# Attention scores and value products of a hybrid decoder block: from zero-padded 128-row matmuls to half-array matmuls issued a block at a time

## Chip, cores and metric

The kernel runs on the eight cores of one Trainium2 chip. The metric is device time in microseconds of the slowest core, as the median over executions. Every core computes one eighth of the tokens and talks to no other core.

## What is computed

The reference is a decoder trunk of two layers on an input of 2 x 8192 x 1024 floats. Cut to what matters here:

```python
for l in range(2):
    x = x + 0.5 * swiglu_1(rms_norm(x))           # 1024 -> 2816 -> 1024
    z = rms_norm(x) @ w_in[l]                     # 1536 columns, cut up among three mixers
    A = sliding_window_attention(q, k, v, sinks)  # 8 query heads, 2 key/value heads, 64 wide, window 128
    B = chunked_spatial_gating(u, v)              # 4 heads: u * (tril(W_s) @ norm(v) + b), chunks of 128
    C = multiscale_pool(p)                        # causal means over 2, 4, 8, 16 tokens, per-group linear
    x = x + concat(A, B, C) @ w_out[l]
    x = x + 0.5 * swiglu_2(rms_norm(x))
out = rms_norm(x)
```

In attention each block of 128 queries sees 256 keys (its own block and the one before), through a band mask and with one learned sink per head in the softmax.

## The kernel before, in words

**Tiling.** A core owns 2048 tokens and recomputes 256 tokens ahead of them: 18 blocks of 128. Activations lie transposed, features on partitions: X (fp32 residual), H (bf16 output of a norm, then of a mixer), aT (hidden of a feed-forward net). The blocks are cut into two halves (the cut is after block 9 in layer 0, after block 10 in layer 1). While the mixer of one half runs, the feed-forward net (FFN) of the other half fills the matrix engine. That gives four mixer stretches: two per layer.

**Matmuls.** Every matmul has a 128 x 128 stationary operand, and a moving operand of 128 to 512 columns. FFN gate and up projections are `s_H,s_FW` groups of 8, the way down is `s_aT,s_FW` in groups of 5 or 6. FFN work uses tiles of 384 tokens in one half and of up to 512 in the other.

**PSUM.** Eight banks: four in pool `pF` (FFN) and four in pool `pG` (everything else). A bank is held from the first write to the last read, and banks of a pool are given out in the order in which the program creates their handles.

**Attention.** `unit` works on one block, one key/value head `ty` and one pair of query heads `gi`: four units a block, 33 blocks, 132 units. A unit is: two score matmuls (256 columns each, L469 with `s_KP,s_QT`); on DVE a masked copy (L828), a maximum (L833) and three operations on a few columns; exponentials on ACT (L839, L841); a sum and a reciprocal on DVE (L843, L844); a scaling on POOL (L845); a transposing DMA on SP's queue (L848); two mask products on POOL (L850). A key/value head is 64 wide, so that its keys fill only half of the 128 rows. `KP` therefore holds each key twice, once per head, with zeros in the other head's rows, and the full 128-row product of Q and KP gives one head's scores. `VP` holds the values in the same way, with zeros in the other head's 64 columns. `pv` makes the value products of two units at once, four matmuls that add up into one bank (`s_PTs,s_VP`). `gmlp` makes four gating products of 128 columns (`s_WT,s_GVN`), of whose 128 output rows only 64 are kept, by two DVE additions on 64 partitions (L872), and POOL multiplies by u (L880).

**Pipeline in program order.** The mixer issues scores unit by unit; the projections that the attention does not need (`fills`) are dealt out two per unit over the first `NFRONT` = 6 units; a pair's value product comes `SKEW` = 2 pairs after its scores. Then comes the output projection (`s_H,s_MW`, DVE adds it to X in L892), and the norm of the next FFN.

**Norm.** `norm_tile` takes 256 or 384 tokens: squares on ACT (L527), sums over the eight feature groups on POOL (L546, L550, L553), one or a few matmuls with a matrix of ones (`s_sqb,s_onesm`), a square root on ACT (L558), a reciprocal on DVE (L560), and eight products on DVE that write H (L570). An FFN tile's first group of 8 matmuls reads all eight.

**The order on the chip.** No engine picks its work at run time. `Prog.schedule`, a list scheduler on the host, goes through the tasks with estimated durations (`t_mm`, `t_dve`, `t_act`, `t_pool`), gives each engine the task that can start first (on PE and SP, mixer and norm tasks before FFN tasks that could start at the same moment), and writes one fixed order per engine. The chip runs these orders with semaphores between engines. So whatever changes a task's size or estimated duration can move any other.

Of the kernel before, what the change touches and what calls it, by code (L numbers as in the profile page):

```python
# [1114 lines left out]
```

How the kernel before makes its waits and increments, by code:

```python
            def run(ename, e):  # L298
                for waits, t in plan[ename]:
                    for k, v in waits:
                        if isinstance(k, tuple):
                            e.wait_ge(dsem[k[1]], v)
                        else:
                            e.wait_ge(esem[k], v)
                    n = len(t.instrs)
                    for j, f in enumerate(t.instrs):
                        ins = f(e)
                        if t.sem is not None:
                            ins.then_inc(dsem[t.sem], 16)
                        elif j == n - 1:
                            ins.then_inc(esem[ename], 1)
# [17 lines left out]
            @block.sync  # L329
            def _(e):
                run("sp", e)
                for t in finals:
                    e.wait_ge(dsem[t.sem], t.val)
```

## Time and profile before

| | us |
|---|---|
| median of 3 runs | 2390.56 (2390.24 to 2392.16) |
| profiled execution: span of the slowest core (core 5) | 2389.9 |
| span of the quickest core (core 2) | 2377.9 |
| PE busy | 2330.7 (98%) |
| PE weight loads busy (beside the matmuls) | 1307.3 (55%) |
| DVE busy | 1395.2 (58%) |
| ACT busy | 771.3 (32%) |
| POOL busy | 762.5 (32%) |
| PE in the chain that ended last | 90% |

The profile gives no time of its own for the execution beyond that span; the median of the runs is 0.7 us above it. PE is the matrix engine, DVE the vector engine, ACT the scalar engine, POOL the general-purpose engine, SP the queue that issues DMAs. A matmul's recorded length is longer than the time after which the next can follow, so matmuls are priced here by the distance from start to start.

### The profile page before, as it was taken

What the parts mean: (1) busy time and instruction counts of PE and PEld (TensorE: products, weight loads), DVE (VectorE), ACT (ScalarE), POOL (GpSimd) and SP (SyncE); (2) the same over time, 40 slices, a digit from 0 to 9 for tenths busy, and PEclk for the clock granted to TensorE, in tenths of its full rate; (3) what the DMA queues carried; (4) which work ended last, traced back from release to release, by engine and by line L of the source; (5) the groups of instructions that cost most, each with busy time, mean ns of one, the idle gap of its engine ahead of it and who ended that gap; (6) DMA issues with size and microseconds to landing.
All of it is one profiled execution on the core that took longest, in us unless ns stands there. A gap on an engine that the chain in (4) does not pass through costs nothing.

```text
span 2389.9 us, 43159 instructions; the slowest of 8 cores (2377.9 to 2389.9 us)
## 1 busy us (share of the span) xinstructions
PE 2330.7 (98%) x13592; PEld 1307.3 (55%) x13592; DVE 1395.2 (58%) x2817; ACT 771.3 (32%) x1743; POOL 762.5 (32%) x1062
## 2 busy tenths in 40 slices
PE   6999999999999999999999999999999999999997
PEld 3566666655555445566665666554454644544444
DVE  5633366867556785733346333758867478576335
ACT  4311255323255333411123111453333633242113
POOL 1300124653224563300022001336633256432111
PEclk9999999999999999999999999999999999999999
DMA  8544434444435444444434344445444444347443
GB/s 213 98 69 69 67 64 75 70 65 80 67 65 86 78 77 78 73 73 65 71 60 72 63 67 67 72 83 84 76 79 75 78 82 77 64 76 150 78 78 93
DMA packets 111581, 189.76 MB, mean 79 GB/s; under 512 B 44288, under 2 KB 78208, under 8 KB 110720
## 3 DMA queue, kind: packets, MB, share of 16 engines
q0 software_dynamic: 66640, 159.93, 42.2%
q1 hardware_dynamic: 44720, 27.08, 4.3%
q8 instruction: 115, 1.88, 0.3%
q14 instruction: 106, 0.87, 0.1%
HBM read 329.83 MB, written 8.39 MB: 142 GB/s over the span
## 4 chain that ended last, share of the span: by engine, by line
PE 90%; DVE 3%; issue 2%; DMA 2%; POOL 2%; ACT 1%; DVEq 0%; POOLq 0%; ACTq 0%; SPq 0%
PE PS L469 90%; DMA s_PTs<-s_Pm 1%; DMA s_FW<-wgu 1%; POOL s_accb L550 1%; POOL s_PTs L850 0%; DMA s_X<-xT 0%; DVE s_smb L835 0%; DVE s_dT L790 0%; DVE s_smb L843 0%; DVE s_X L624 0%; ACT s_sqb L527 0%; ACT s_Eb L839 0%; DVE s_X L570 0%; DVE PS L828 0%; DVE s_stm L608 0%
## 5 line engine op out<-in xcount | busy, mean ns | idle before, releaser
L469 PE MATMUL PS<-s_H,s_FW 128*128 128x384 bf16 (+1 forms) x7040 | 1329.5, 348 | 7.3 <-DMA s_FW<-wgu 5.1
L469 PEld LDWEIGHTS PS<-s_H,s_FW 128*128 128x128 bf16 x7040 | 688.0, 98 | 594.0 <-issue 14.3
L469 PE MATMUL PS<-s_aT,s_FW 128*128 128x384 bf16 (+3 forms) x3600 | 668.8, 344 | 4.8 <-DVE s_X L624 2.5
L611 DVE TENSOR_TENSOR s_aT<-s_stm,PS 128x384 bf16<-128x384 f32 (+1 forms) x440 | 266.3, 606 | 494.4 <-PE PS L469 476.8
L469 PEld LDWEIGHTS PS<-s_aT,s_FW 128*128 128x128 bf16 x3600 | 349.0, 98 | 293.0 <-issue 12.5
L624 DVE SCALAR_TENSOR_TENSOR s_X<-PS,s_X 128x384 f32<-128x384 f32 (+3 forms) x656 | 388.0, 597 | 185.4 <-PE PS L469 183.3
L603 ACT ACTIVATE s_stm<-PS 128x384 f32<-128x384 f32 (+1 forms) x242 | 123.4, 510 | 698.5 <-PE PS L469 693.8
L640 POOL DMA_DIRECT2D s_FW<-wdn x128 | 93.6, 731 | 542.1 <-PE PS L469 539.8
L469 PE MATMUL PS<-s_H,s_MW 128*128 128x384 bf16 (+2 forms) x1632 | 254.4, 313 | 0.0
L632 POOL DMA_DIRECT2D s_FW<-wgu x176 | 98.8, 561 | 478.8 <-PE PS L469 457.2
L527 ACT ACTIVATE s_sqb<-s_X 128x768 bf16<-128x768 f32 (+2 forms) x172 | 132.4, 789 | 248.9 <-DVE s_X L624 118.5
L469 PEld LDWEIGHTS PS<-s_H,s_MW 128*128 128x128 bf16 x1632 | 159.0, 98 | 88.0 <-issue 0.8
L606 ACT ACTIVATE s_stm<-PS 128x512 f32<-128x512 f32 (+1 forms) x198 | 111.1, 562 | 264.5 <-PE PS L469 241.1
L850 POOL TENSOR_TENSOR s_PTs<-s_PTs,s_masks 128x256 bf16<-128x256 bf16 x264 | 170.9, 670 | 28.1 <-DMA s_PTs<-s_Pm 27.6
L608 DVE SCALAR_TENSOR_TENSOR s_stm<-s_stm,PS 128x512 f32<-128x512 f32 (+1 forms) x198 | 126.5, 639 | 82.4 <-ACT s_stm L606 80.7
L570 DVE SCALAR_TENSOR_TENSOR s_H<-s_X,s_cvec,PS 128x384 bf16<-128x384 f32 (+1 forms) x288 | 168.5, 588 | 9.7 <-DVE PS L560 0.5
L550 POOL TENSOR_TENSOR s_accb<-s_accb,s_sqb 128x768 f32<-128x768 f32 (+1 forms) x72 | 112.4, 1561 | 90.7 <-ACT s_sqb L527 76.8
L839 ACT ACTIVATE s_Eb<-PS,s_smb 128x128 f32<-128x128 f32 x264 | 94.6, 366 | 132.1 <-DVE s_smb L837 84.8
L845 POOL TENSOR_TENSOR s_Pm<-s_Eb,s_smb 128x256 bf16<-128x256 f32 x132 | 80.4, 613 | 124.7 <-DVE s_smb L844 35.5
L560 DVE RECIPROCAL PS<-PS 128x384 f32<-128x384 f32 (+2 forms) x43 | 102.2, 2376 | 20.8 <-ACT PS L558 20.7
L828 DVE COPY_PREDICATED PS<-s_masks,PS 128x256 f32<-128x256 uint16 x132 | 53.7, 423 | 64.4 <-PE PS L469 64.0
L546 POOL TENSOR_TENSOR s_accb<-s_sqb 128x768 f32<-128x768 bf16 (+1 forms) x36 | 55.8, 1551 | 110.2 <-ACT s_sqb L527 109.9
(76 smaller groups left out, 1221.4 us busy)
## 6 DMA issues: line engine op xcount, KB each, us to landing
s_FW<-wgu POOLq DMA_DIRECT2D x176, 512.0 KB, 5.8
s_FW<-wdn POOLq DMA_DIRECT2D x64, 384.0 KB, 5.0
s_FW<-wdn POOLq DMA_DIRECT2D x64, 320.0 KB, 4.5
s_MW<-win POOLq DMA_DIRECT2D x24, 512.0 KB, 6.1
s_MW<-wout POOLq DMA_DIRECT2D x16, 512.0 KB, 6.2
s_X<-xT SPq DMA_DIRECT2D x5, 1536.0 KB, 19.1
out<-s_X SPq DMA_DIRECT2D x6, 768.0 KB, 3.9
out<-s_X SPq DMA_DIRECT2D x6, 512.0 KB, 4.7
```

The costliest lines, as they stand in the source:

```text
L469: return lambda e: e.matmul(out(), lhsT=lhsT(), rhs=rhs(), start=start, stop=stop)
L527: P.add("act", [lambda e, : e.activation(out=sqb[:, q.i, :, 0:NT].rearrange("p k (b t) -> p b k t", t=128), in_=X[:, b0:b1, 2 * i:2 * i + ...
L550: P.add("pool", [lambda e, q=q: e.tensor_tensor(out=lane(accb), in0=lane(accb), in1=lane(sqb[:, q.i, :, :]), op=ALU.add)], t_pool(2 * NT), ...
L560: P.add("dve", [lambda e: e.reciprocal(out=gb(h)[:, 0:NT], in_=gb(h)[:, 0:NT])], 0.15 + NT / 160.0, wr=[h], cls=cls)
L570: P.add("dve", [lambda e, k=k: e.scalar_tensor_tensor(out=dst(k), in0=xs(b0, b1, k), scalar=cv(gcol + k), in1=tv(gb(h)[:, 0:NT]), op0=ALU. ...
L603: P.add("act", [lambda e: e.activation(out=stm[:, s.i, 0:NT], in_=fb(g)[:, 0:NT], func=AF.Silu)], t_act(NT), rd=[g], wr=[s], func="silu")
L606: P.add("act", [lambda e: e.activation(out=stm[:, s.i, 0:NT], in_=fb(g)[:, 0:NT], func=AF.Tanh, scale=0.5)], t_act(NT), rd=[g], wr=[s], fu ...
L608: P.add("dve", [lambda e: e.scalar_tensor_tensor(out=stm[:, s.i, 0:NT], in0=stm[:, s.i, 0:NT], scalar=1.0, in1=fb(g)[:, 0:NT], op0=ALU.add ...
L611: P.add("dve", [lambda e: e.tensor_tensor(out=aT[:, j, l0:l1], in0=stm[:, s.i, 0:NT], in1=fb(u)[:, 0:NT], op=ALU.mult)], t_dve(NT), rd=[s, ...
L624: P.add("dve", [lambda e: e.scalar_tensor_tensor(out=xs(a0, a1, d), in0=tv(fb(o)[:, 0:NT]), scalar=0.5 if mode == "silu" else 0.25, in1=xs ...
L632: t = P.add("pool", [lambda e: e.dma_start(out=FW[:, w.i, :], in_=wgu_d[fid, c])], 1.0, wr=[w], sem="ring", nbytes=128 * 4096, lag=0.5, af ...
L850: P.add("pool", [lambda e, kb=kb: e.tensor_tensor(out=PTs[:, pt.i, 2 * kb:2 * kb + 2, :], in0=PTs[:, pt.i, 2:4, :], in1=wide(256 + kb * 12 ...
```

## The change

Keys and values are stored without zeros. A block's eight score matmuls (both heads, all four query pairs) become one PE task: each uses 64 rows of the array, the upper and the lower half in turn, and the task opens all four banks of `pG`. The four units of the block then follow without matmuls of their own. A block's eight value matmuls and four gating matmuls become one PE task as well: each writes 64 output rows, column halves in turn, into two banks. It is issued one block late, behind the next block's four units and eight fills. The two bias additions on 64 partitions become one on 128. `Prog.schedule` is told that such a task takes 0.15 us plus half the time of its matmuls. The startup zeroing of KP and VP goes, a copy between halves becomes two POOL copies instead of three, one ACT copy instead of two brings in keys, one DVE copy instead of two brings in values.

```diff
-NFRONT = 6
 FILLS = 2
-SKEW = 2
+GROUPS = ((0, 1),)
...
-        KP = sb("KP", [128, 2, HT + 128], BF16)
-        VP = sb("VP", [128, 10, 2, 128], BF16)
+        KP = sb("KP", [128, HT + 128], BF16)
+        VP = sb("VP", [128, 10, 128], BF16)
...
-            def unit(b, ty, gi, pt):
+            def scores(b, gis):
                 q0, q1 = (b - ob0) * 128, (b - ob0 + 1) * 128
                 k0, k1 = (b - base - 1) * 128, (b - base + 1) * 128
-                s, E, pm, sm = pG.new(), pE.new(), pPm.new(), psm.new()
+                ss = {(gi, ty): pG.new() for gi in gis for ty in range(2)}
+                rq = rs(rQ, *[(2 * gi + i, b - base) for gi in gis for i in range(2)])
+                P.add("pe", [mm(lambda gi=gi, ty=ty, i=i: gb(ss[gi, ty])[:, i * 256:(i + 1) * 256],
+                                lambda gi=gi, ty=ty, i=i: QT[ty * 64:(ty + 1) * 64, 2 * gi + i, q0:q1],
+                                lambda ty=ty: KP[ty * 64:(ty + 1) * 64, k0:k1], True, True)
+                             for gi in gis for i in range(2) for ty in range(2)],
+                      0.15 + t_mm(*[256] * (2 * len(gis))), rd=rq + rs(rKP, b - base - 1, b - base), wr=list(ss.values()))
+                return ss
+
+            def unit(b, ty, gi, pt, s):
+                E, pm, sm = pE.new(), pPm.new(), psm.new()
...
-                P.add("pe", [mm(lambda i=i: gb(s)[:, i * 256:(i + 1) * 256], lambda i=i: QT[:, 2 * gi + i, q0:q1],
-                                lambda: KP[:, ty, k0:k1], True, True) for i in range(2)],
-                      t_mm(256, 256), rd=rs(rQ, (2 * gi, b - base), (2 * gi + 1, b - base)) + rs(rKP, b - base - 1, b - base), wr=[s])
...
+            def pv(b, pts):
                 q0, q1 = (b - ob0) * 128, (b - ob0 + 1) * 128
...
+                o, g, tg = pG.new(), pG.new(), ptg.new()
+                ins = [mm(lambda gi=gi, ty=ty: gb(o)[ty * 64:(ty + 1) * 64, gi * 256:(gi + 1) * 256],
+                          lambda ty=ty, kb=kb: VP[:, b - base - 1 + kb, ty * 64:(ty + 1) * 64],
+                          lambda gi=gi, ty=ty, kb=kb: PTs[:, pts[gi, ty].i, 2 * kb:2 * kb + 2, :].rearrange("p i q -> p (i q)"),
+                          kb == 0, kb == 1) for gi in range(2) for kb in range(2) for ty in range(2)]
+                ins += [mm(lambda h=h: gb(g)[(h % 2) * 64:(h % 2 + 1) * 64, (h // 2) * 128:(h // 2 + 1) * 128],
+                           lambda h=h: GVN[:, b - ob0, h * 64:(h + 1) * 64],
+                           lambda h=h: WT[:, h * 128:(h + 1) * 128], True, True) for h in range(4)]
+                P.add("pe", ins, 0.15 + t_mm(256, 256, 256, 256, 128, 128),
+                      rd=list(pts.values()) + rs(rVP, b - base - 1, b - base) + rs(rGV, b - ob0) + [rWT], wr=[o, g], lag=0.5)
...
+                P.add("dve", [lambda e: e.tensor_tensor(out=tgb[:, tg.i, :], in0=gb(g)[:, 0:256], in1=biasB[:], op=ALU.add)],
+                      t_dve(256), rd=[g, rbias], wr=[tg])
...
+                pts = {}
+                for gis in GROUPS:
+                    ss = scores(b, gis)
+                    for gi in gis:
+                        for ty in range(2):
+                            pts[gi, ty] = pPTs.new()
+                            unit(b, ty, gi, pts[gi, ty], ss[gi, ty])
+                    for _ in range(FILLS * 2 * len(gis)):
+                        next(fill, None)
+                late.append((b, pts))
+                if len(late) > 1:
+                    pv(*late.pop(0))
```

Other line numbers fall by up to five or rise by two: before's L469, L560, L570, L611, L624 are L468, L557, L567, L608, L621 of the changed kernel.

**Place 1: PE in the steady state of the first mixer (layer 0, first half), beside FFN gate and up matmuls.** Before, scores (`s_KP,s_QT`), value products (`s_PTs,s_VP`) and gating products (`s_WT,s_GVN`) lie scattered:

```order
L469 MATMUL PS<-s_H,s_FW 128x384 x56
L469 MATMUL PS<-s_PTs,s_VP 128x256 x4
L469 MATMUL PS<-s_KP,s_QT 128x256 x4
L469 MATMUL PS<-s_WT,s_GVN 128x128 x4
L469 MATMUL PS<-s_H,s_FW 128x384 x16
L469 MATMUL PS<-s_PTs,s_VP 128x256 x4
L469 MATMUL PS<-s_H,s_FW 128x384 x8
L469 MATMUL PS<-s_KP,s_QT 128x256 x4
L469 MATMUL PS<-s_H,s_FW 128x384 x24
L469 MATMUL PS<-s_PTs,s_VP 128x256 x4
L469 MATMUL PS<-s_KP,s_QT 128x256 x2
```

and now:

```order
L468 MATMUL PS<-s_KP,s_QT 128x256 x8
L468 MATMUL PS<-s_H,s_FW 128x384 x56
L468 MATMUL PS<-s_PTs,s_VP 64x256 x8
L468 MATMUL PS<-s_WT,s_GVN 64x128 x4
L468 MATMUL PS<-s_H,s_FW 128x384 x16
L468 MATMUL PS<-s_KP,s_QT 128x256 x8
L468 MATMUL PS<-s_aT,s_FW 128x384 x72
L468 MATMUL PS<-s_PTs,s_VP 64x256 x8
L468 MATMUL PS<-s_WT,s_GVN 64x128 x4
L468 MATMUL PS<-s_aT,s_FW 128x384 x12
L468 MATMUL PS<-s_KP,s_QT 128x256 x8
```

The same work stands in two pieces a block, eight scores and, 56 to 72 FFN matmuls later, twelve products of the block before; 12 to 24 FFN matmuls follow before the next scores.

**Place 2: PE at the end of the second half's mixer in layer 0, where the output projection (`s_H,s_MW`) ends and the first half's FFN of layer 1 (`s_H,s_FW` 128x384) begins, with the norm's matmuls (`s_sqb,s_onesm`) and the rest of the other half's FFN (128x512) between.** Before:

```order
L469 MATMUL PS<-s_H,s_MW 128x384 x176
L469 MATMUL PS<-s_H,s_FW 128x512 x16
L469 MATMUL PS<-s_sqb,s_onesm 128x384
L469 MATMUL PS<-s_H,s_FW 128x512 x56
L469 MATMUL PS<-s_sqb,s_onesm 128x384
L469 MATMUL PS<-s_H,s_FW 128x512 x56
L469 MATMUL PS<-s_sqb,s_onesm 128x384
L469 MATMUL PS<-s_H,s_FW 128x512 x8
L469 MATMUL PS<-s_aT,s_FW 128x512 x80
L469 MATMUL PS<-s_H,s_FW 128x384 x32
L469 MATMUL PS<-s_sqb,s_onesm 128x384
L469 MATMUL PS<-s_H,s_FW 128x384 x72
```

and now:

```order
L468 MATMUL PS<-s_H,s_MW 128x384 x192
L468 MATMUL PS<-s_H,s_FW 128x512 x16
L468 MATMUL PS<-s_sqb,s_onesm 128x384
L468 MATMUL PS<-s_H,s_FW 128x512 x8
L468 MATMUL PS<-s_aT,s_FW 128x512 x45
L468 MATMUL PS<-s_sqb,s_onesm 128x384
L468 MATMUL PS<-s_aT,s_FW 128x512 x35
L468 MATMUL PS<-s_sqb,s_onesm 128x384
L468 MATMUL PS<-s_H,s_FW 128x384 x16
L468 MATMUL PS<-s_sqb,s_onesm 128x384
L468 MATMUL PS<-s_H,s_FW 128x384 x32
L468 MATMUL PS<-s_sqb,s_onesm 128x384
```

Of the other half's FFN, 216 matmuls of 512 columns stood behind the last projection and ahead of the new FFN's first matmul; now it is 104. The rest was moved ahead of it, into the mixer. DVE's order in the same place, from the fifth product of the first tile's norm after its second reciprocal on, is now:

```order
L567 SCALAR_TENSOR_TENSOR s_H<-s_X,s_cvec,PS 128x384
L621 SCALAR_TENSOR_TENSOR s_X<-PS,s_X 128x4x128
L567 SCALAR_TENSOR_TENSOR s_H<-s_X,s_cvec,PS 128x384
L621 SCALAR_TENSOR_TENSOR s_X<-PS,s_X 128x4x128
L567 SCALAR_TENSOR_TENSOR s_H<-s_X,s_cvec,PS 128x384
L557 RECIPROCAL PS<-PS 128x384
L567 SCALAR_TENSOR_TENSOR s_H<-s_X,s_cvec,PS 128x384 x10
L608 TENSOR_TENSOR s_aT<-s_stm,PS 128x384
L567 SCALAR_TENSOR_TENSOR s_H<-s_X,s_cvec,PS 128x384
L557 RECIPROCAL PS<-PS 128x384
L567 SCALAR_TENSOR_TENSOR s_H<-s_X,s_cvec,PS 128x384 x2
L608 TENSOR_TENSOR s_aT<-s_stm,PS 128x384
```

The reciprocal of the third tile, ten products and the reciprocal of the other half's first tile stand in a row.

**Place 3: PE at the end of the first half's mixer in layer 1, the same transition one half later.** Before:

```order
L469 MATMUL PS<-s_H,s_MW 128x256 x8
L469 MATMUL PS<-s_aT,s_FW 128x512 x15
L469 MATMUL PS<-s_sqb,s_onesm 128x384
L469 MATMUL PS<-s_aT,s_FW 128x512 x20
L469 MATMUL PS<-s_H,s_FW 128x512 x32
L469 MATMUL PS<-s_sqb,s_onesm 128x384
L469 MATMUL PS<-s_H,s_FW 128x512 x48
L469 MATMUL PS<-s_sqb,s_onesm 128x256
L469 MATMUL PS<-s_H,s_FW 128x512 x80
L469 MATMUL PS<-s_aT,s_FW 128x512 x80
L469 MATMUL PS<-s_H,s_FW 128x512 x24
L469 MATMUL PS<-s_sqb,s_onesm 128x384
```

and now:

```order
L468 MATMUL PS<-s_H,s_MW 128x256 x8
L468 MATMUL PS<-s_H,s_FW 128x512 x16
L468 MATMUL PS<-s_sqb,s_onesm 128x384
L468 MATMUL PS<-s_aT,s_FW 128x512 x50
L468 MATMUL PS<-s_sqb,s_onesm 128x384
L468 MATMUL PS<-s_aT,s_FW 128x512 x25
L468 MATMUL PS<-s_sqb,s_onesm 128x256
L468 MATMUL PS<-s_aT,s_FW 128x512 x5
L468 MATMUL PS<-s_sqb,s_onesm 128x384
L468 MATMUL PS<-s_H,s_FW 128x512 x16
L468 MATMUL PS<-s_sqb,s_onesm 128x384
L468 MATMUL PS<-s_H,s_FW 128x512 x48
```

Between the last projection and the first 512-column matmul of the new FFN there were 275 matmuls of 512 columns (up to the aT x80); now there are 96, and a norm matmul of the other half stands right behind the last five.

## Rows read from the trace of the kernel before

**Rows 1.** The page, part 1: busy time, share, instructions by engine.

```profile
PE 2330.7 (98%) x13592; PEld 1307.3 (55%) x13592; DVE 1395.2 (58%) x2817; ACT 771.3 (32%) x1743; POOL 762.5 (32%) x1062
```

**Rows 2.** The page, part 4: the chain that ended last, by engine.

```profile
PE 90%; DVE 3%; issue 2%; DMA 2%; POOL 2%; ACT 1%; DVEq 0%; POOLq 0%; ACTq 0%; SPq 0%
```

**Rows 3.** Cores view, the slowest core: span, granted clock.

```profile
core 5: 2389.9 us, clock 0.996
```

**Rows 4.** Groups by line and form, PE: operation, count | busy, mean ns | idle before, releaser.

```profile
L469 PE MATMUL PS<-s_KP,s_QT 128*128 128x256 bf16 x264 | 45.7, 275 | 8.9 <-ACT s_smb L841 7.9 <-DVE s_tgb L872 0.9
L469 PE MATMUL PS<-s_PTs,s_VP 128*128 128x256 bf16 x264 | 39.6, 272 | 5.6 <-POOL s_PTs L850 5.2
...
L469 PE MATMUL PS<-s_WT,s_GVN 128*128 128x128 bf16 x132 | 12.7, 219 | 0.9 <-ACT s_smb L841 0.9
```

**Rows 5.** Timeline of PE inside mixers: start us, length us, operation.

```profile
470.01 2.11 PE L469 MATMUL PS<-s_aT,s_FW 128*128 128x384 bf16 x12
...
799.09 0.60 PE L469 MATMUL PS<-s_PTs,s_VP 128*128 128x256 bf16 x4
799.53 0.60 PE L469 MATMUL PS<-s_KP,s_QT 128*128 128x256 bf16 x4
799.96 0.39 PE L469 MATMUL PS<-s_WT,s_GVN 128*128 128x128 bf16 x4
800.19 3.62 PE L469 MATMUL PS<-s_H,s_FW 128*128 128x512 bf16 x16
```

**Rows 6.** Tile view of QT: duration ns min/median/max.

```profile
L469 PE MATMUL PS<-s_KP,s_QT x264: 269/273/421, 353.1 to 2031.3; 128*128 128x256 bf16 x132
```

**Rows 7.** Timeline of PE, end of the second half's mixer in layer 0.

```profile
936.10 3.62 PE L469 MATMUL PS<-s_H,s_FW 128*128 128x512 bf16 x16
939.55 0.33 PE L469 MATMUL PS<-s_sqb,s_onesm 128*128 128x384 bf16 x1
...
964.05 0.33 PE L469 MATMUL PS<-s_sqb,s_onesm 128*128 128x384 bf16 x1
```

**Rows 8.** Timeline of DVE in the same stretch.

```profile
942.38 2.57 DVE L560 RECIPROCAL PS<-PS 128x384 f32<-128x384 f32 x1
...
961.33 0.61 DVE L570 SCALAR_TENSOR_TENSOR s_H<-s_X,s_cvec,PS 128x384 bf16<-128x384 f32 x1
961.86 0.68 DVE L608 SCALAR_TENSOR_TENSOR s_stm<-s_stm,PS 128x512 f32<-128x512 f32 x1
...
969.36 1.87 DVE L624 SCALAR_TENSOR_TENSOR s_X<-PS,s_X 128x512 f32<-128x512 f32 x3
...
982.00 0.60 DVE L570 SCALAR_TENSOR_TENSOR s_H<-s_X,s_cvec,PS 128x384 bf16<-128x384 f32 x1
```

**Rows 9.** Timeline of PE, end of the first half's mixer in layer 1.

```profile
1759.85 3.40 PE L469 MATMUL PS<-s_aT,s_FW 128*128 128x512 bf16 x15
...
1802.37 17.45 PE L469 MATMUL PS<-s_aT,s_FW 128*128 128x512 bf16 x80
```

**Rows 10.** Groups by line and form, DVE.

```profile
L611 DVE TENSOR_TENSOR s_aT<-s_stm,PS 128x384 bf16<-128x384 f32 x264 | 145.8, 553 | 363.3 <-PE PS L469 349.6 <-ACT s_stm L603 8.2 <-ACT s_sqb L527 3.8
...
L828 DVE COPY_PREDICATED PS<-s_masks,PS 128x256 f32<-128x256 uint16 x132 | 53.7, 423 | 64.4 <-PE PS L469 64.0 <-issue 0.2
L833 DVE TENSOR_REDUCE s_smb<-PS 128x2 f32<-128x256 f32 x132 | 52.6, 414 | 4.2 <-DVE PS L828 1.9
...
L570 DVE SCALAR_TENSOR_TENSOR s_H<-s_X,s_cvec,PS 128x256 bf16<-128x256 f32 x40 | 19.0, 474 | 1.0
...
L560 DVE RECIPROCAL PS<-PS 128x256 f32<-128x256 f32 x8 | 14.1, 1758 | 0.7 <-ACT PS L558 0.6
```

**Rows 11.** Groups of PE, 555 to 583 us.

```profile
L469 PE MATMUL PS<-s_aT,s_FW 128*128 128x384 bf16 x83 | 14.3, 325 | 2.5 <-DVE s_stm L608 1.2 <-DVE s_X L624 1.0 <-DVE s_aT L611 0.3
...
L469 PE MATMUL PS<-s_sqb,s_onesm 128*128 128x384 bf16 (+1 forms) x3 | 0.9, 306 | 0.8 <-POOL s_sqb L553 0.8
```

More of the change, by code:

```diff
@@ L701, in k_tile @@
                 x0, x1 = (a0 - base) * 128, (a1 - base) * 128
-                P.add("act", [lambda e, hh=hh: e.activation(out=KP[hh * 64:(hh + 1) * 64, hh, x0:x1],
-                                                            in_=gb(g)[hh * 64:(hh + 1) * 64, 0:N], func=AF.Copy) for hh in range(2)],
-                      2 * t_act(N), rd=[g, rcb], wr=rs(rKP, *range(a0 - base, a1 - base)))
+                P.add("act", [lambda e: e.activation(out=KP[:, x0:x1], in_=gb(g)[:, 0:N], func=AF.Copy)],
+                      t_act(N), rd=[g], wr=rs(rKP, *range(a0 - base, a1 - base)))
             def v_block(w, b):
@@ L710, in v_block @@
                       t_mm(*[128] * 8), rd=[w] + hr(b, b + 1), wr=[g])
-                P.add("dve", [lambda e, hh=hh: e.tensor_copy(out=VP[:, b - base, hh, hh * 64:(hh + 1) * 64],
-                                                             in_=gb(g)[:, hh * 64:(hh + 1) * 64]) for hh in range(2)],
-                      2 * t_dve(64), rd=[g, rcb], wr=rs(rVP, b - base))
+                P.add("dve", [lambda e: e.tensor_copy(out=VP[:, b - base, :], in_=gb(g)[:, 0:128])],
+                      t_dve(128), rd=[g], wr=rs(rVP, b - base))
             def q_tile(w, o, c, a0, a1):
@@ L864, in gmlp @@
[L864 to L879 removed]
+            def pv(b, pts):
+                q0, q1 = (b - ob0) * 128, (b - ob0 + 1) * 128
+                o, g, tg = pG.new(), pG.new(), ptg.new()
[8 more added lines that the diff above has]
+                      rd=list(pts.values()) + rs(rVP, b - base - 1, b - base) + rs(rGV, b - ob0) + [rWT], wr=[o, g], lag=0.5)
+                P.add("act", [lambda e: e.activation(out=H[:, 0:4, b * 128:(b + 1) * 128],
+                                                     in_=gb(o).rearrange("p (c q) -> p c q", c=4), func=AF.Copy)],
+                      t_act(512), rd=[o], wr=yr(b, 0, 4))
+                P.add("dve", [lambda e: e.tensor_tensor(out=tgb[:, tg.i, :], in0=gb(g)[:, 0:256], in1=biasB[:], op=ALU.add)],
+                      t_dve(256), rd=[g, rbias], wr=[tg])
@@ L932, in mixer @@
             late = []
-            n = 0
             for b in range(ob0, zb1):
-                o = Handle(pG)
-                for gi in range(2):
-                    pts = []
-                    for ty in range(2):
-                        pts.append(pPTs.new())
-                        unit(b, ty, gi, pts[ty])
-                        n += 1
-                        if n <= NFRONT:
-                            for _ in range(FILLS):
-                                next(fill, None)
-                    late.append((b, gi, pts, o))
-                    if n == NFRONT:
-                        for _ in fill:
-                            pass
-                    if n >= NFRONT and len(late) > SKEW:
-                        pv(*late.pop(0))
+                pts = {}
[10 more added lines that the diff above has]
+                    pv(*late.pop(0))
             while late:
```

32 lines of the change are left out of this document (3 added, 29 removed).

## The prediction, as put on record before the changed kernel ran

> **What bounds the kernel now.** I read the busy shares first: PE is busy 98% of the span, DVE, the next, 58% [rows 1]. The chain that ended last lies on PE for 90% and on DVE for 3% [rows 2]. The slowest core has the granted clock 0.996 [rows 3], so there is no slow clock to win back. A matmul's recorded length overlaps the next one's, so PE is nearly a solid row of matmuls, and time comes off in two ways only: fewer matmul steps, or fewer gaps. I then read the groups by form for the matmuls that the change touches [rows 4], the timeline for what a step costs [rows 5], and last the places where a mixer ends [rows 7 to 9], since the change lets the planner write a new order and those places live on work that happens to stand there.
>
> **Steps and gaps of the attention.** Four score matmuls run from first start to last end in 0.60 us [rows 5], one alone takes 0.273 [rows 6]; the step is (0.60 - 0.273)/3 = 0.109 us. Value matmuls have the same 0.60 and so the same step. Gating matmuls start at 799.96, the next work at 800.19: 0.23/4 = 0.057. FFN matmuls step by (2.11 - 0.325)/11 = 0.162 at 384 columns [rows 5, 11] and 0.216 at 512 (936.10 to 939.55 for sixteen [rows 7]). There are 264 score, 264 value and 132 gating matmuls [rows 4]. Ahead of them PE idled 8.9, 5.6 and 0.9 us [rows 4], 15.4 in all: waits for softmax, which the change neither lengthens nor removes for certain.
>
> **The sum, against the span of 2389.9 us.**
>
> *A, half the steps.* If two half-array matmuls go at once, 528 x 0.109 / 2 = 28.8 and 132 x 0.057 / 2 = 3.8 us come off: **-32.5**. Bounds: nothing if the halves run one after the other, -32.5 if the overlap is full; no row shows two matmuls at once. I take the full value, as the two row halves read different rows and write different banks, and the two column halves write different partitions.
>
> *B, changing the shape.* PE goes from full-array to half-array work and back twice a block: 4 x 33 = 132 changes. No change of shape stands in the trace. From below a change costs nothing. From above it costs the wait until the array is empty: a lone matmul's length less its step, 0.273 - 0.109 = 0.164 us, 21.6 in all. I take the middle, 0.08, as the loads of weights may still run ahead of it: **+10.6**. The Trainium skill ("TensorEngine Tiling (Array Packing)", Key Properties) says that a change of tiling mode drains TensorE; it gives no figure. By that the sum would take the upper bound, 11 us more; whether the trace agrees no row here shows.
>
> *C, the cover at two transitions.* At place 2 the new FFN's first tile needs all of H from a chain of norms, and other FFN work must fill PE meanwhile. Before, 216 matmuls x 0.216 = 46.7 us stood there, and H was ready only at 982.6 [rows 8]. Now there are 104, or 22.5 us. On the clock of before: the first norm matmul starts at 939.55 as it did; then 8 + 45 FFN matmuls (11.4) bring the second at 951.1; then 35 (7.6) end at 958.7, and the new FFN's first 48 matmuls, which read all three tiles, would end at 958.7 + 48 x 0.162 = 966.5. DVE is later. Its reciprocal comes 2.83 us after the norm matmul (939.55 to 942.38 [rows 7, 8]), at 953.9. From there to the eighth product of the third tile the new order of DVE has three reciprocals (2.57 each), seven L621 of 512 columns (1.87/3 = 0.62), twenty products (0.53 each, 961.33 to 961.86) and two L608 (0.55) [rows 8, 10]: 7.7 + 4.3 + 10.6 + 1.1 = 23.7, so 977.6. Eight more matmuls, 1.3, end at 978.9: **+12.4**. At place 3, 275 matmuls or 59.4 us of cover (they ran from 1759.85 to 1802.37 + 17.45 = 1819.8 [rows 9]) become 96, or 20.7. The last projection ends at 1759.85; sixteen FFN matmuls, the norm, fifty more: the second norm matmul at 1774.2; its reciprocal at 1777.0. To the reciprocal of the other half's first tile DVE then has one reciprocal of 384 columns and one of 256 (2.57 and 1.76), ten products of 384 and four of 256 (0.53, 0.47 - 0.08 = 0.39), six L621 (0.62) [rows 8, 10]: 14.9, so 1791.9; then 2.57 for that reciprocal and 2.0 for the last products. PE, which could have done the first 16 matmuls by 1781.0 + 3.5 = 1784.5, does them by 1796.5 + 1.7 = 1798.2: **+13.7**. Bounds for both: 20 if DVE can take part of this in gaps before, 32 if the waits of POOL's squares add to it.
>
> *D, one old gap.* Between 555 and 583 us PE idled 2.5 + 0.8 = 3.3 [rows 11], at the end of the first mixer. There the new order leaves FFN work behind the projection as it did, but the scattered products that shared DVE with it are gone: **-3.3**.
>
> *E, softmax in a lump.* DVE now takes four masked copies and two maxima ahead of the next FFN eviction: 4 x 0.423 + 2 x 0.414 = 2.5 us [rows 10]. Inside a run of gate and up matmuls the four FFN banks cover it (two pairs are 5.2 us). Where scores stand just ahead of a way down, as at place 1 (scores, then aT x72), the first down matmuls wait for evictions behind that lump. I count five such places and take about 1.4 us each, the lump less some 1 us of matmuls: **+7**; bounds 0 and 8 x 2.5 = 20.
>
> The 15.4 us of waits stay as they are. Taken at nothing, with their cover: the single copies of keys and values, the single bias addition, one POOL copy less (DVE and POOL are idle a third of the span and more, PE runs FFN matmuls meanwhile), and the startup zeroing (DVE waits for the first tokens then). Scores that need all four banks of `pG` at once make them free later for the projections; FFN work stands in between, so this too costs nothing unless it shows in the waits.
>
> Sum: -32.5 + 10.6 + 12.4 + 13.7 - 3.3 + 7 = +7.9, a span of 2397.8. The median of the runs shown is 0.7 above the profiled span, so **2398**. A measurement of this kernel can tell about 0.2%, 4.8 us, from no change: under 2385.8 is faster, over 2395.4 slower.
>
> **The rivals.**
>
> *The column halves do not overlap.* Then value and gating products keep their 14.4 + 3.8 = 18.2 us: 2416. For it: each such pair reads the same 128 rows. Against it: nothing in the rows. The Trainium skill ("TensorE: Matmul & The Clock Gate", The mechanism) says that a weight load overlaps matmuls in flight only if its row group differs, which speaks for this rival; it is rows of before that give the 18.2. The trace agrees as far as it goes: weight loads are 55% of the span beside PE's 98% [rows 1], all in the background of matmuls on the same rows, so the rule as worded cannot be the whole of it here. Chance 0.16.
>
> *Changing shape is free.* B falls away: 2387, within the bound of no change. For it: rows 5 show three kinds of products of different column counts in a row without a seam. Chance 0.20.
>
> *The slack comes back: faster.* A block's value products now stand 56 to 72 FFN matmuls (9 to 12 us) behind the scores of the next block, and a full block behind their own softmax. If that takes the waits for softmax away, the 15.4 us go, and if the four banks cover the lump, E goes too: 2398 - 15.4 - 7 = 2376. It decides at the point where the chain from scores to masked weights is shorter than the 20 us or so between a block's scores and its products. Against it: 8.9 of the 15.4 are ahead of scores, which still wait for the bank that an earlier exponential frees. Chance 0.13.
>
> *No overlap at all.* The change would not do what it says: A falls away, 2398 + 32.5 = 2430. Chance 0.07.
>
> **How the numbers follow.** The forecast has 0.42, with its own range of 2390 to 2408. The low end is the forecast with B at nothing and C at its lower bound, 2398 - 10.6 - 6 = 2381; the high end is the column rival with B at its upper bound, 2416 + 11 = 2427. Outside lie most of the slack rival and the case of no overlap, 0.18 in all. Slower: two thirds of the forecast (0.28), the column rival (0.16), no overlap (0.07): 0.51. Faster: the slack rival (0.13) and a third of free shape changes (0.07): 0.20. The rest, 0.29, is no difference that can be told.
>
> **What would show it.** In the changed trace eight scores should start within about 4 x 0.109 = 0.44 us plus a seam, and twelve products within 0.55. If eight value products take 0.87, the column rival is right. A seam shows as the distance from an FFN matmul's start to the next product's start beyond its step. C shows as two idle stretches of 12 to 14 us on PE, released by H's products (L567) in front of `s_H,s_FW`, near 955 to 980 and 1780 to 1800. E shows as waits of 1 to 2 us for L608 in front of `s_aT,s_FW` inside the mixers. The forecast is wrong if the two transitions show no such stretch, if PE's mixer stretches shrink by less than half of A, or if PE's waits for softmax fall under 5 us.

## The result: slower, by 0.9%

| | before | changed |
|---|---|---|
| median, us | 2390.4 | 2410.7 |
| ratio to before, 95% interval | | 1.009 (1.0074 to 1.0106) |
| span of the profiled execution, us | 2389.9 | 2409.2 |
| PE busy, us | 2330.7 | 2319.2 (core 5) |

One of the changed kernel's four executions took 2634.0 us with four cores at a granted clock of 0.89 to 0.90, and medians and ratios here and below leave out such executions (with it the median is 2411.7). The sign is clear: +20 us, where +8 was forecast. The slowest core of the profiled execution, core 0, lacks the records of 109 matmuls, so busy shares are taken from core 5, which has all and a span of 2409.0 us; parts 1 and 4 of its page:

```profile
PE 2319.2 (96%) x13592; PEld 1274.8 (53%) x13592; DVE 1360.6 (56%) x2745; ACT 739.5 (31%) x1711; POOL 763.7 (32%) x1060
...
PE 85%; DVE 4%; issue 3%; DMA 3%; POOL 3%; ACT 1%; SPq 0%; DVEq 0%; POOLq 0%; ACTq 0%
```

PE is busy 11.5 us less than in [rows 1] and the span is 19.1 longer, so PE's idle time grew by 31 us, from 59 to 90. In the chain that ended last PE's share fell from 90% [rows 2] to 85%. All rows of the changed kernel below are of core 0.

**The matmuls that were changed.** Groups by form, the weight load of the FFN first and then two of the three matmuls that answer to [rows 4]; ahead of the third, the gating products, PE idles 0.0:

```profile
L468 PEld LDWEIGHTS PS<-s_H,s_FW 128*128 128x128 bf16 x7040 | 686.8, 98 | 627.0 <-issue 44.4
...
L468 PE MATMUL PS<-s_PTs,s_VP 128*64 128x256 bf16 x264 | 21.1, 282 | 3.2 <-POOL s_PTs L852 3.2
L468 PE MATMUL PS<-s_KP,s_QT 64*128 64x256 bf16 x264 | 20.1, 272 | 0.1
```

The waits ahead of them fell from 15.4 to 3.3 us; they turned up elsewhere, below. A score and a product burst in the second mixer, timeline of PE (start, length, operation); these lines answer to [rows 5]:

```profile
794.70 1.67 PE L468 MATMUL PS<-s_H,s_FW 128*128 128x512 bf16 x7
796.30 0.61 PE L468 MATMUL PS<-s_KP,s_QT 64*128 64x256 bf16 x8
796.85 1.90 PE L468 MATMUL PS<-s_H,s_FW 128*128 128x512 bf16 x8
...
801.11 4.04 PE L468 MATMUL PS<-s_aT,s_FW 128*128 128x512 bf16 x18 [1.07 <-DVE s_smb L837]
805.08 0.63 PE L468 MATMUL PS<-s_PTs,s_VP 128*64 128x256 bf16 x8
805.54 0.28 PE L468 MATMUL PS<-s_WT,s_GVN 128*64 128x128 bf16 x4
805.75 2.76 PE L468 MATMUL PS<-s_aT,s_FW 128*128 128x512 bf16 x12
```

Eight scores take 0.55 us from their start to the next FFN matmul's (796.30 to 796.85), where eight steps of 0.109 would be 0.87. Eight value products take 0.46, then four gating products with the way back 0.21. Entering costs too: after seven FFN steps from 794.70 the next would have started at 796.21, the scores start at 796.30, 0.09 later; after 18 from 801.11, 805.00 against 805.08. A block is 0.55 + 0.67 + 0.17 = 1.39 us, against 1.97 before.

**The two transitions.** End of the second half's mixer in layer 0, timeline of PE; the stretch of [rows 7], in brackets what ended an idle time:

```profile
948.37 0.33 PE L468 MATMUL PS<-s_sqb,s_onesm 128*128 128x384 bf16 x1
...
969.48 0.32 PE L468 MATMUL PS<-s_sqb,s_onesm 128*128 128x384 bf16 x1 [1.20 <-POOL s_sqb L550]
974.12 4.87 PE L468 MATMUL PS<-s_H,s_FW 128*128 128x384 bf16 x16 [4.32 <-DVE s_H L567]
...
979.35 2.76 PE L468 MATMUL PS<-s_H,s_FW 128*128 128x384 bf16 x16
988.33 4.60 PE L468 MATMUL PS<-s_H,s_FW 128*128 128x384 bf16 x16 [6.22 <-DVE s_H L567]
992.77 0.33 PE L468 MATMUL PS<-s_sqb,s_onesm 128*128 128x384 bf16 x1
```

PE waits 4.32 and 6.22 us for the norm's products on DVE (L567). The first 48 matmuls of the new FFN are done at 992.77. DVE in that stretch, and the one line of DVE at the second transition that is used below:

```profile
980.81 0.56 DVE L608 TENSOR_TENSOR s_aT<-s_stm,PS 128x384 bf16<-128x384 f32 x1 [2.22 <-PE PS L468]
...
982.61 2.57 DVE L557 RECIPROCAL PS<-PS 128x384 f32<-128x384 f32 x1 [0.72 <-ACT PS L555]
...
1830.90 2.57 DVE L557 RECIPROCAL PS<-PS 128x384 f32<-128x384 f32 x1 [1.97 <-ACT PS L555]
```

The reciprocal for the other half's first tile (982.61) stands between the last products of the third tile, and DVE itself idles 2.22 us for a first gate and up pair that PE makes late. End of the first half's mixer in layer 1, the stretch of [rows 9]:

```profile
1802.09 0.33 PE L468 MATMUL PS<-s_sqb,s_onesm 128*128 128x384 bf16 x1
...
1829.67 0.48 PE L468 MATMUL PS<-s_sqb,s_onesm 128*128 128x384 bf16 x1 [7.89 <-POOL s_sqb L550]
1835.98 4.70 PE L468 MATMUL PS<-s_H,s_FW 128*128 128x512 bf16 x15 [5.84 <-DVE s_H L567]
1840.52 0.33 PE L468 MATMUL PS<-s_sqb,s_onesm 128*128 128x384 bf16 x1
```

Here the norm matmul of the other half waits 7.89 us for POOL's sums of squares, and the new FFN 5.84 more for DVE. The POOL operation that released that norm matmul:

```profile
1828.53 0.99 POOL L550 TENSOR_TENSOR s_sqb<-s_accb 128x384 bf16<-128x384 f32 x1
```

It ends at 1829.52, the norm matmul starts at 1829.67, and DVE, idle for 1.97 us by then, takes the reciprocal at 1830.90. So POOL's sums, and not DVE's queue, set the time of that reciprocal. Windows over both stretches: length, then busy us (count) of PE, weight loads, DVE, ACT and POOL, then the granted clock, DMA share and GB/s:

```profile
985.00:990.00 5.00, 1.67 (x6) 0.84 (x7) 4.79 (x10) 1.64 (x3) 3.37 (x3) 0.53 0.02 5
...
1825.00:1830.00 5.00, 0.33 (x1) 0.10 (x1) 3.93 (x9) 1.34 (x2) 4.24 (x3) 0.50 0.60 105
...
1840.00:1845.00 5.00, 5.00 (x25) 2.25 (x23) 4.16 (x5) 4.93 (x7) 1.24 (x2) 1.00 0.00 0
```

The granted clock goes to 0.50, the lower of the two levels (1.2 GHz), in stretches in which PE had just been idle for 4 to 8 us, and is back at 1.00 by 1840 to 1845.

PE's waits over the whole span (total, times, longest), of after:

```profile
PE PS L468 <- DVE s_H L567: 22.8, 5, 6.2
...
PE PS L468 <- POOL s_sqb L550: 13.1, 9, 7.9
PE PS L468 <- DVE s_smb L839: 4.3, 3, 2.7
...
PE PS L468 <- DVE s_aT L608: 4.0, 4, 2.0
...
PE PS L468 <- DVE s_smb L837: 2.3, 3, 1.1
```

### The profile page after: what moved, and what is told of

It reads as the page before. It is cut to its first block, busy times and chain, and to the rows that moved or that the text cites. A ratio compares the mean times of both kernels' runs of the same rounds, so it can differ in the third digit from the quotient of the medians.

```text
span 2409.2 us, 42697 instructions; the slowest of 8 cores (2391.7 to 2409.2 us)
## 1 busy us (share of the span) xinstructions
PE 2313.0 (96%) x13483; PEld 1275.9 (53%) x13592; DVE 1362.2 (57%) x2745; ACT 739.4 (31%) x1711; POOL 763.7 (32%) x1060
## 4 chain that ended last, share of the span: by engine, by line
PE 83%; issue 4%; DMA 4%; DVE 3%; POOL 3%; ACT 2%; SPq 0%; DVEq 0%; POOLq 0%; ACTq 0%
PE PS L468 83%; DMA s_PTs<-s_Pm 3%; POOL s_accb L547 1%; DVE s_X L621 1%; ACT s_sqb L524 1%; DVE s_H L567 0%; POOL s_Pm L847 0%; DVE PS L557 0%; POOL s_accb L543 0%; DMA s_X<-xT 0%; POOL s_PTs L852 0%; DVE s_smb L835 0%; SPq L850 0%; DVE s_smb L837 0%; POOL s_Eb L776 0%
## 5 line engine op out<-in xcount | busy, mean ns | idle before, releaser
L468 PE MATMUL PS<-s_H,s_FW 128*128 128x384 bf16 (+1 forms) x6964 | 1321.7, 349 | 29.0 <-DVE s_H L567 22.8
L468 PEld LDWEIGHTS PS<-s_H,s_FW 128*128 128x128 bf16 x7040 | 686.8, 98 | 627.0 <-issue 44.4
L468 PE MATMUL PS<-s_aT,s_FW 128*128 128x384 bf16 (+3 forms) x3567 | 662.3, 343 | 16.6 <-DVE s_smb L839 4.3
L608 DVE TENSOR_TENSOR s_aT<-s_stm,PS 128x384 bf16<-128x384 f32 (+1 forms) x440 | 266.6, 606 | 511.1 <-PE PS L468 501.3
L468 PEld LDWEIGHTS PS<-s_aT,s_FW 128*128 128x128 bf16 x3600 | 347.4, 98 | 314.4 <-issue 30.0
L621 DVE SCALAR_TENSOR_TENSOR s_X<-PS,s_X 128x384 f32<-128x384 f32 (+3 forms) x656 | 388.4, 598 | 177.4 <-PE PS L468 175.9
L468 PE MATMUL PS<-s_H,s_MW 128*128 128x384 bf16 (+2 forms) x1632 | 254.9, 314 | 0.0
L468 PEld LDWEIGHTS PS<-s_H,s_MW 128*128 128x128 bf16 x1632 | 159.4, 98 | 89.0 <-issue 1.5
L852 POOL TENSOR_TENSOR s_PTs<-s_PTs,s_masks 128x256 bf16<-128x256 bf16 x264 | 170.1, 672 | 13.1 <-DMA s_PTs<-s_Pm 12.4
L567 DVE SCALAR_TENSOR_TENSOR s_H<-s_X,s_cvec,PS 128x384 bf16<-128x384 f32 (+1 forms) x288 | 166.4, 588 | 9.2 <-DVE s_H L567 0.9
L557 DVE RECIPROCAL PS<-PS 128x384 f32<-128x384 f32 (+2 forms) x43 | 102.2, 2376 | 25.4 <-ACT PS L555 25.3
L884 DVE TENSOR_TENSOR s_X<-PS,s_X 128x384 f32<-128x384 f32 (+1 forms) x96 | 50.4, 525 | 63.2 <-PE PS L468 63.2
```

Source lines behind the costliest of these rows:

```text
L468: return lambda e: e.matmul(out(), lhsT=lhsT(), rhs=rhs(), start=start, stop=stop)
L557: P.add("dve", [lambda e: e.reciprocal(out=gb(h)[:, 0:NT], in_=gb(h)[:, 0:NT])], 0.15 + NT / 160.0, wr=[h], cls=cls)
L567: P.add("dve", [lambda e, k=k: e.scalar_tensor_tensor(out=dst(k), in0=xs(b0, b1, k), scalar=cv(gcol + k), in1=tv(gb(h)[:, 0:NT]), op0=ALU. ...
L608: P.add("dve", [lambda e: e.tensor_tensor(out=aT[:, j, l0:l1], in0=stm[:, s.i, 0:NT], in1=fb(u)[:, 0:NT], op=ALU.mult)], t_dve(NT), rd=[s, ...
L621: P.add("dve", [lambda e: e.scalar_tensor_tensor(out=xs(a0, a1, d), in0=tv(fb(o)[:, 0:NT]), scalar=0.5 if mode == "silu" else 0.25, in1=xs ...
L852: P.add("pool", [lambda e, kb=kb: e.tensor_tensor(out=PTs[:, pt.i, 2 * kb:2 * kb + 2, :], in0=PTs[:, pt.i, 2:4, :], in1=wide(256 + kb * 12 ...
```

## Experiments

Each kernel was timed beside the kernel before. Ratios are to before, with a 95% interval; the changed kernel's is 1.009 (1.0074 to 1.0106).

### e1: the halves in a row instead of in turn

```diff
-                             for gi in gis for i in range(2) for ty in range(2)],
+                             for ty in range(2) for gi in gis for i in range(2)],
...
-                          kb == 0, kb == 1) for gi in range(2) for kb in range(2) for ty in range(2)]
+                          kb == 0, kb == 1) for ty in range(2) for gi in range(2) for kb in range(2)]
...
-                           lambda h=h: WT[:, h * 128:(h + 1) * 128], True, True) for h in range(4)]
+                           lambda h=h: WT[:, h * 128:(h + 1) * 128], True, True) for h in (0, 2, 1, 3)]
```

> The changed kernel with the matmuls of a burst sorted by half: four scores on the upper row half, then four on the lower; four value products into one column half, then four into the other; gating 0, 2, 1, 3. Planner costs and so the order on every engine are as in the changed kernel. Theory 1 (two halves overlap only when neighbours in issue order use different halves): scores take 7 steps of 0.109 plus the seam, 0.88 us instead of 0.55, products some 1.05 instead of 0.67; 33 blocks x 0.71 = +23, about 2435 us. Rival (each half has its own queue, so the order within a burst does not matter): 0.55 and 0.67 stay, 2412 us.

A single execution, the profiled one, gives its time: 2408.2 us, against 2410.7 of the changed kernel's. The bursts settle it (timeline of PE):

```profile
803.13 0.64 PE L468 MATMUL PS<-s_PTs,s_VP 128*64 128x256 bf16 x8
...
803.82 2.76 PE L468 MATMUL PS<-s_aT,s_FW 128*128 128x512 bf16 x12
806.51 0.62 PE L468 MATMUL PS<-s_KP,s_QT 64*128 64x256 bf16 x8
807.07 9.24 PE L468 MATMUL PS<-s_aT,s_FW 128*128 128x512 bf16 x42
```

Eight scores with four upper halves ahead of four lower ones take 0.56 us, twelve products 0.69. Theory 1 falls: within a burst the order of the halves does not matter, the two halves overlap anyway. In the trace of e1's scores the eight still start in pairs, 13 ns apart, with about 0.11 us from pair to pair, so it is two matmuls at a time that halve the step, and not a half-array matmul that steps faster by itself.

### e2: two banks at a time

```diff
-GROUPS = ((0, 1),)
+GROUPS = ((0,), (1,))
```

> The changed kernel with GROUPS = ((0,), (1,)): four scores in two banks at a time instead of eight in four. Theory 2 (a block in four banks at once makes the mixer a serial chain, so that it takes in some 100 to 170 more FFN matmuls before its last projection and leaves too few behind it): by the order FFN matmuls between the first scores and the last projection fall from 992, 768, 768, 712 to 856, 688, 627, 618, close to 808, 664, 597, 595 before the change; the stalls of 17 and 17 us at the two transitions fall below 5 together, two more seams a block cost 33 x 2 x 0.06 = 4: about 2382 us. Rival (the transitions stall because products are one block late, or because softmax comes in lumps on DVE): the stalls stay, 2412 to 2416 us.

Measured: 2378.6 us, ratio 0.9944 (0.9929 to 0.9959), faster than before. The end of the second half's mixer in layer 0:

```profile
957.07 14.48 PE L468 MATMUL PS<-s_aT,s_FW 128*128 128x512 bf16 x65
971.39 5.36 PE L468 MATMUL PS<-s_H,s_FW 128*128 128x384 bf16 x32
```

Of the idle time 0.19 us is left in this stretch, and the new FFN's first 32 matmuls run in one piece; at the second transition no wait over 0.2 us is left. Theory 2 holds so far: with four scores at a time the stalls are gone. The edit halves two things at once, the banks that a burst opens and the number of units that come to DVE and ACT together, so which of the two lengthened the mixer is not told apart, here or below.

### e3: the old pipeline with half arrays

The loop and the per-pair value products of before were put back around the new matmuls:

```diff
-GROUPS = ((0, 1),)
+NFRONT = 6
+SKEW = 2
...
+                    ss = scores(b, (gi,))
...
+                    late.append((b, gi, pts, o))
...
+                    if n >= NFRONT and len(late) > SKEW:
+                        pv(*late.pop(0))
```

> The pipeline of before (NFRONT 6, SKEW 2, value products per pair of units) with the half-array matmuls: four scores in two banks, four value products, gating behind the second four; planner charged 0.06 a burst. If the half arrays alone are worth what the bursts of the changed kernel show (a block 0.55 + 0.67 instead of 1.97 us with four seams of about 0.06), eight seams a block give -0.75 + 0.24 = -0.51 us, -17 in all, and nothing is lost at the transitions: about 2374 us. If the half arrays are worth nothing in this pipeline, 2390.

Measured: 2380.6 us, ratio 0.9953 (0.9938 to 0.9969). The half arrays gain 11 us in the old pipeline, not 17. Two things were wrong in the expectation. My 0.06 for a seam was too low: its order on PE has 244 changes of shape, and at the 0.10 us that the changed kernel shows they leave 32.5 - 24.4 = 8 us of the half steps; the span less PE's waits, 2334.0 us against 2342.0 before, is 8.0 shorter. And something was lost at the transitions, where PE waits 5.7 us:

```profile
956.67 3.73 PE L469 MATMUL PS<-s_aT,s_FW 128*128 128x512 bf16 x10 [3.19 <-DVE s_aT L609]
...
1795.26 18.03 PE L469 MATMUL PS<-s_aT,s_FW 128*128 128x512 bf16 x75 [2.46 <-DVE s_aT L609]
```

All its waits together are 3.2 us less than before, which makes up the 11. The next experiments on the seam are e7 and e8.

### e4: extra matmuls in the idle stretches

```diff
+WARMS = ((10658, 26), (10657, 40), (5744, 30), (5711, 21))
...
+        for at, n in WARMS:
+            warm(at, n)
```

`warm` puts one PE task of n matmuls, ones by ones, 384 columns, ahead of the matmul with that number; it writes the bank that the next task starts afresh.

> The changed kernel with 21, 30, 40 and 26 extra matmuls of 384 columns on a matrix of ones, put ahead of four FFN or norm matmuls that wait at the two transitions; their results are overwritten. They fill most of the idle stretches of 4.3, 6.2, 7.9 and 5.8 us. Theory 3 (the stalls cost more than their idle time, because the granted clock falls to 0.5 behind them): the granted clock stays near 1 there, the 48 FFN matmuls of the first transition take 7.8 us instead of 12.2, the 16 of the second 3.5 instead of 4.7: -6 us, 2406. Rival (PE is slow there for another reason, such as waits for buffers): the clock or the lengths stay, 2412 or a little more.

Measured: ratio 1.0072 (1.0057 to 1.0088); the interval overlaps that of the changed kernel. The first transition, timeline of PE on core 4:

```profile
947.52 0.33 PE L469 MATMUL PS<-s_sqb,s_onesm 128*128 128x384 bf16 x1
...
968.81 3.57 PE L469 MATMUL PS<-s_onesm 128*128 128x384 bf16 x21
973.29 2.76 PE L469 MATMUL PS<-s_H,s_FW 128*128 128x384 bf16 x16 [0.91 <-DVE s_H L568]
...
987.51 2.76 PE L469 MATMUL PS<-s_H,s_FW 128*128 128x384 bf16 x16 [1.35 <-DVE s_H L568]
990.41 0.32 PE L469 MATMUL PS<-s_sqb,s_onesm 128*128 128x384 bf16 x1
```

Sixteen matmuls of 384 columns take 2.76 us here, 4.87 and 4.60 in the changed kernel: the clock is back. But PE then waits for H all the same. From the first norm matmul to the end of the third group it is 990.41 - 947.52 = 42.9 us against 992.77 - 948.37 = 44.4; at the second transition the same difference is 1.4. Against core 4 of the changed kernel, where the same two stretches take 44.7 and 39.9 us, the gain is 1.8 and 2.9. So the lower clock cost 3 to 5 us of the two stalls, less than the 6 of theory 3.

### e5: FFN work held back

The last quarter of the FFN beside these two mixers got a dependence on the mixer's last products:

```diff
+                if c0 + G == NFC:
+                    P.kept.append(kd)
...
+            if (l == 0) != first:
+                hold_back(P.lastpv)
```

> The changed kernel, but the last quarter of the FFN that runs beside the second mixer of layer 0 and beside the first of layer 1 (240 matmuls each) may start only when the mixer's last products have been issued. Theory 2 (a chain through the four banks sets the length of the mixer, and FFN work only fills it): by the order FFN matmuls between the first scores and the last projection fall from 768 to 632 in both mixers, PE idles for about 136 x 0.216 = 29 us in each mixer, and the two transition stalls of 17 us go: 2412 + 2 x (29 - 17) = about 2436 us. Rival (the planner took the FFN work early without need, the mixer could run on without it): the stalls go and nothing comes in their place, 2412 - 34 = 2378.

Measured: 2424.4 us, ratio 1.0135 (1.0119 to 1.0151), slower than the changed kernel. PE at the end of the second mixer of layer 0:

```profile
883.55 0.61 PE L469 MATMUL PS<-s_KP,s_QT 64*128 64x256 bf16 x8 [3.02 <-DVE s_smb L855]
896.49 1.07 PE L469 MATMUL PS<-s_PTs,s_VP 128*64 128x256 bf16 x8 [12.33 <-POOL s_PTs L862]
...
904.25 1.06 PE L469 MATMUL PS<-s_PTs,s_VP 128*64 128x256 bf16 x8 [6.49 <-POOL s_PTs L862]
...
991.62 5.36 PE L469 MATMUL PS<-s_H,s_FW 128*128 128x384 bf16 x32
```

With no FFN work to fill in, the last two blocks show their chain bare: scores at 883.55, products 12.9 us later, the last products 7.8 after that. So the mixer could not have gone on without the FFN work; the planner had not taken it in needlessly. With that work kept for it, the transition runs through: the new FFN's first 32 matmuls come in one piece at 991.62. The cost was less than theory 2's 24 us, since only the last blocks ran without fill, some 22 us of waits a mixer, but the rival's 34 us of gain are excluded.

### e6: four banks, products two blocks late

```diff
-                if len(late) > 1:
+                if len(late) > 2:
...
-        pPTs = BufPool(8)
+        pPTs = BufPool(12)
```

> The changed kernel with the products two blocks late instead of one (12 instead of 8 buffers for the transposed weights). Theory 2 (the four banks make the chain, not the lateness of the products): FFN matmuls before the last projection stay at 977, 768, 760, 712 by the order, the stalls at both transitions stay, 2412 give or take 5. Rival (products that come only one block late hold up the chain): stalls and waits for masked weights go, 2400 or less.

Measured: ratio 1.0073 (1.0052 to 1.0095), the profiled execution 2409.8 us: as the changed kernel. PE's waits for the norm's products and for POOL's sums are 18.5 and 11.5 us there, against 22.8 and 13.1, and the stalls stand where they stood:

```profile
991.17 4.93 PE L468 MATMUL PS<-s_H,s_FW 128*128 128x384 bf16 x16 [6.10 <-DVE s_H L567]
...
1829.65 0.48 PE L468 MATMUL PS<-s_sqb,s_onesm 128*128 128x384 bf16 x1 [7.89 <-POOL s_sqb L550]
```

A second block of slack for the products doesn't shorten the chain; the bursts of eight scores in four banks do the harm.

### e7: two banks, products two blocks late

Both edits, e2's and e6's.

> Scores in two banks at a time (as e2) and products two blocks late (as e6). By the order FFN matmuls before the last projection fall to 752, 610, 562, 588, below those before the change. e2 still waited 5.4 us for masked weights, 5.5 for softmax's small steps and 6.8 for the norm's products; with a second block of slack most of the first two go and the cover grows: about 2370 us, against 2379 of e2. Rival (e2 already has all that the banks give): 2379.

Measured: 2374.2 us (2373.5 to 2375.3), ratio 0.9925 (0.9911 to 0.994): the best of the study, 0.75% faster than before. It lies half-way between the expected 2370 and the rival's 2379, and its interval overlaps e2's (0.9929 to 0.9959), so what the second block of slack adds to e2 is not clear.

A burst of four scores in this kernel:

```profile
801.01 0.40 PE L468 MATMUL PS<-s_KP,s_QT 64*128 64x256 bf16 x4
801.34 2.76 PE L468 MATMUL PS<-s_aT,s_FW 128*128 128x512 bf16 x12
```

801.01 to 801.34 is 0.33 us, where eight scores took 0.55: four more cost 0.22, so a half step is 0.055, and 0.11 is left for the way back.

### e8: one more change of shape in each burst

```diff
+                ins.insert(2, mm(lambda: gb(ss[gis[0], 0])[:, 256:384], lambda: onesm[:], lambda: onesm[:], True, True))
```

> The kernel of e7 with one full-array matmul of 128 columns (ones by ones, overwritten at once) put into the middle of each burst of four scores: 66 more changes of shape there and 66 back, all else and the planner's costs as in e7. Theory 4 (a change of shape costs one weight load that cannot run ahead, about 0.10 us each way, whatever stands around it): a burst grows from 0.33 to 0.33 + 0.055 + 0.20 = 0.58 us, 66 x 0.26 = +17, about 2391 us against 2374. Rival (the 0.2 us belong to the start and end of a task, to its waits and semaphores): only the step of 0.055 is added, +4, about 2378.

Measured: 2388.5 us, ratio 0.9994 (0.9982 to 1.0005).

```profile
795.07 0.28 PE L468 MATMUL PS<-s_KP,s_QT 64*128 64x256 bf16 x2
795.29 0.23 PE L468 MATMUL PS<-s_onesm 128*128 128x128 bf16 x1
795.45 0.28 PE L468 MATMUL PS<-s_KP,s_QT 64*128 64x256 bf16 x2
795.67 5.35 PE L468 MATMUL PS<-s_H,s_FW 128*128 128x512 bf16 x24
```

The burst grew from 0.33 to 0.60 us (795.07 to 795.67): 0.27, of which 0.055 is the step of the extra matmul. Over 66 bursts that is 18 us on PE, and 14 to 16 of them reached the end (2388.5 against 2374.2; by the ratios 16). Theory 4 holds: a change of shape costs about 0.1 us each way, in the middle of a task as well as at its ends.

## Why the prediction was right on the sign and 13 us short

The forecast was slower with 0.51, at 2398 within 2381 to 2427; 2410.7 lies inside. Its own narrower range, 2390 to 2408, was missed. Against the profiled span the sum was +7.9 and the result +19.3, 11.4 more; the rest of the 13 us lies between span and median, which stood 0.7 apart before and 1.5 now, and in rounding. By its steps:

**A, half the steps, -32.5: right in full.** Scores and products both step at half the old distance: by the bursts of four and of eight (0.55 - 0.33)/4 = 0.055 instead of 0.109, and eight value products take 0.46 instead of 0.87. The column rival is dead: its 18 us would have left eight value products at 0.87. The Trainium skill ("TensorE: Matmul & The Clock Gate", The mechanism) has weight loads overlap only for other row groups; the column halves, which share their rows, overlapped here just the same.

**B, changing the shape, +10.6: too small.** By the rows of the changed kernel a block takes 1.39 us instead of 1.97, so A and B together are 33 x 0.58 = -19.1, and B is +13.4: 0.10 a change, where I took the middle of 0 and 0.164. e8 shows the same 0.1 each way by itself. The free-change rival is dead as well. The Trainium skill ("TensorEngine Tiling (Array Packing)", Key Properties) says that changing the mode drains TensorE, and the trace agrees that a change costs time: 0.1 us, not the 0.164 that the forecast took for a whole emptying. That is as long as one weight load, 98 ns by the groups above; the reading that just this one load can no longer run ahead is argued, not shown apart.

**C, the cover at the two transitions, +26.1: the right two places, too small by 8.6, and at the second not by the chain that was forecast.** The changed kernel comes to the first transition 8.8 us later than before (its first norm matmul at 948.37, before at 939.55) and to the second 38.8 later (the last projection ends at 1802.09 - 16 x 0.216 = 1798.6, before at 1759.85). On its clock the forecast ends were 978.9 + 8.8 = 987.7 and 1798.2 + 38.8 = 1837.0; measured are 992.77 and 1840.52. Undisturbed ends would have been 966.5 + 8.8 = 975.3 and 1784.5 + 38.8 = 1823.3, so the stalls cost 17.5 and 17.2.

Two steps were wrong. The smaller is when H is ready: PE could start at 988.33 and 1835.98, where the forecast had 986.4 and 1835.3, 2.6 us later together. At the first transition DVE's fixed order made it wait for PE in turn (2.22 us idle at 980.81). At the second the forecast let DVE's queue set the reciprocal for the other half, at 1791.9 + 38.8 = 1830.7. It came at 1830.90, but DVE had been idle for 1.97 us by then: POOL's sums of squares set the time, which the forecast had only as an upper bound. That the two agree is luck.

The larger is the tail behind it. I let 8 matmuls remain when H's last product is done, but a task's waits stand ahead of its first matmul and the group's other half follows, so 16 remain: 1.3 and 1.7 us more. And those 16 ran at the lower clock, 4.4 us at the first transition and 4.5 at the second, where 2.6 and 3.5 would do. The tail is 6.0 of the 8.6 us. The sign that the forecast named, one idle stretch of 12 to 14 us at each place in front of the new FFN, was not met as worded: PE waits 4.32 and 6.22 us for DVE at the first, and 7.89 for POOL and 5.84 for DVE at the second.

That these stalls come from the lost cover, and the lost cover from bursts of eight scores in four banks, is shown by three runs together: with four scores in two banks the stalls go (e2), with more slack for the products they stay (e6), and FFN work that is kept for the transition takes the stall away there but is missing in the mixer (e5). By the order, FFN matmuls between a mixer's first scores and its last projection had grown from 808, 664, 597, 595 to 992, 768, 768, 712. Whether it is the banks or the lump of eight scores' softmax that lengthens the mixer stays open.

**D and E, -3.3 and +7: each near its size, but the sum is right by luck.** What is left of 19.3 after -19.1 and +34.7 is +3.7, as forecast. The old gap did go: where PE idled 3.3 us at the end of the first mixer, 0.3 is left. The waits behind the softmax lump are there: for L839, L837 and L608 PE waits 4.3, 2.3 and 4.0 us, 8.6 of them inside mixers. But the 15.4 us ahead of scores and products, which the sum left as they were, shrank to 3.3. That is a sign of being wrong that the forecast itself had named (under 5). The **slack rival** was right in this, and undone by others of nearly the same size that no term had: 4.0 us for the pooling mixer's operands (L785) against 1.0 before, 2.0 behind the last mixer, and smaller ones.

A's steps came out, and D and E nearly; of the 11.4 us that the sum was short, C has 8.6 and B 2.8.

## What to carry to other kernels

In a program whose order is fixed ahead, price a change to one stage by what fills the engines at the next stage's start: here the matmuls were 19 us cheaper, and the stage's longer chain used up other work that had covered two norms, which cost 35. Here a burst that opened all four buffers of a pool did it, and two buffers at a time did not (2410.7 us against 2378.6). When a task waits, count everything that the task and its partner still have to do after the wait, at the clock that an idle engine is left with.
